# Three groups of three tiles in place of four groups: 0 to 2, 3 to 5, 6 to 8

## The chip, the cores and the metric

One core of one Trainium2 chip runs the whole kernel. The metric is device time in microseconds (us) of one launch; smaller is better. The engines are TensorE (PE for its matmuls, PEld for its weight loads), VectorE (DVE), ScalarE (ACT), GpSimd (POOL) and SyncE (SP), each with a program of its own; they meet only through semaphores. All plain transfers go through SP's queue, all gathers through POOL's.

## What is computed

One layer of a hybrid encoder over 1024 prompt tokens and 64 sample tokens, model width 1024, all in float32. Cut to what matters here:

```
h    = rmsnorm(x, g_attn)
p    = h @ w_in                            # 3608 projected columns, and 3 x 1024 gates
o    = [gated linear attention, forgetting attention over all earlier tokens,
        cross-attention into 256 memory tokens]
x    = x + (sum_b sigmoid(gate_b) * (o_b @ w_branch_b)) @ w_out
hb   = rmsnorm(x, g_ffn)
q    = hb @ peer_w_q;  s = q . sub_keys    # 8 heads, 2 sides, 128 keys
idx  = the 16 best of (16 best of side 1) + (16 best of side 2);  g = softmax of their scores
a    = gelu(u_tab[idx] . hb)               # 16 experts for each token and head
y    = x + sum (g * a) * v_tab[idx]
```

The memory keys and values (`mem_keys_values`) are computed once, and the product `peer_w_q . sub_keys` is folded once into one 1024 x 2048 matrix `rw`, so that a token's scores are `hb @ rw`.

## The kernel before

Tokens lie in nine tiles: tiles 0 to 7 are 128 prompt tokens each, tile 8 is the 64 sample tokens. The work of a tile has two halves.

The **front** of a group of tiles (`front_steps`) brings it from x to expert scores, and reads all dense weights once for the group, through two buffers `W` that alternate:

- `in_prep`: load x, norm, transpose into `hT_in` (the first projection waits for all tiles of the group).
- `in_unit(g, k, j)`: chunk k (of 8, 451 columns) of the projection for tile j of the group, 16 matmul instructions; stored to `proj` in DRAM.
- the mixer of each tile (`mix` steps 0 to 9, and in between the `fox` steps, one for each of 8 heads and two more; a tile with four or more earlier blocks has two sub-steps a head). Tile after tile: P and the scratch are single buffers. Sample tile 8 has `past` steps ahead.
- `gate(g, k, b)`: 24 units of 24 matmul instructions, all tokens of the group as the moving columns (128 to 384).
- `out`: the output projection, residual and second norm, tile by tile; each tile's transposes wait for its norm.
- `sco(g, k, j)`: score block k (of 4, 512 columns, that is two expert heads) for tile j, 16 matmul instructions of 512 columns, stored to `sc_sp`.

The **experts** of a tile: for each of 8 heads DVE picks the 16 best of two sides (`pick`, in four pieces) and then works in pairs of experts, 64 pairs a tile (32 for tile 8). Of each pair POOL issues two gathers of 128 rows of 8 KB out of `uv` (`gather`, L1815, into a ring of 8 slots, 3 pairs ahead), DVE takes the dot product with h (`dot`, L1700), ACT the gelu and weight (`weigh`), and the value rows are added either by PE with a diagonal matrix (L1181) or by DVE (`values`, L1716). `rows_apart` says which: beside an `in_unit`, `gate`, `out` or `sco` step both rows go to DVE, else one, and none in the last group.

`make_plan` writes one order for all engines, the list PLAN of (expert step, front steps beside it). The front of group 0 stands alone, then a step `start`, then the pairs of group g with the front steps of group g+1 spread evenly over them by the weights in `front_steps` (the last 16 pairs of a group have none). The pairs of the last group stand alone. The groups were

```
GROUPS = ([0], [1, 2], [3, 4, 5], [6, 7, 8])
```

so PLAN has four fronts, of 1, 2, 3 and 3 tiles. The entries of the front of group 0 also carry 23 steps `pre(e)`: e = 0 to 6 the memory keys and values, from e = 6 the 16 folds of `rw` (16 matmul instructions each, L1165, one PSUM tile `p_y`, evacuated in turn by ACT, L1388, and DVE, L1774). Before, pre(0) stands beside in_prep(0, 0), and pre(8) to pre(22) beside the mixer of tile 0. At one plan entry ACT and DVE do the expert step (here pre) first, PE and SP the front step first. pre(0) on ACT waits for ten loads.

Each fold is stored to `rw_sp` by a DMA of its own, out of two small buffers. `start` loads the scores of heads 0 and 1 of tile 0 after a wait for all score stores of the group (`scores_stored`), DVE picks the first head, and the first three pairs are gathered.

Of the kernel before, what the change touches and what calls it, by code (L numbers as in the profile page):

```python
# [43 lines left out]
GROUPS = ([0], [1, 2], [3, 4, 5], [6, 7, 8])  # L44
# [102 lines left out]
def make_plan():  # L147


    plan = [(None, [s]) for s, _ in front_steps(0)]  # L150
    for e in range(PRE_STEPS):
        at = e if e < 8 else e + 2
        plan[at] = (("pre", e), plan[at][1])
    plan.append((("start",), []))
    for g in range(len(GROUPS)):
        pairs = [("pair", i, r, q) for i in GROUPS[g] for r in range(HEADS) for q in range(pairs_of(i))]
        ahead = front_steps(g + 1) if g + 1 < len(GROUPS) else []
# [127 lines left out]
def layer(nc, c, t_in, outs, dram, ctx):  # L285
# [107 lines left out]
    wq = [rflat[:, 10240 + k * 1024:11264 + k * 1024] for k in range(3)]  # L393
    rw = [rcube(13312 + k * 1024, DT, NK) for k in range(2)]
# [129 lines left out]
    def _(sp):  # L524
        def load_item(k):
# [10 lines left out]
            elif kind == "sco":  # L536
                if g == 0 and n == 0:
                    for r in range(2):
                        sp.wait_ge(s_rw[r], 16 * HEADS)
# [23 lines left out]

        def in_prep(g, p):
            t0, n = first_of(g), len(GROUPS[g])
            if p == 0:
# [8 lines left out]
                open_run(("in", g, 0))  # L575
            elif p + 1 < n:
                sp.wait_ge(s_h, t0 + p)
                load_x(t0 + p + 1)
# [172 lines left out]
        def load_sc(n):  # L751
            i, r = ALL_HEADS[n]
            g = next(g for g in range(len(GROUPS)) if i in GROUPS[g])
            if r == 0 and i == first_of(g):
                scores_stored(g)
# [20 lines left out]
        def pre(e):  # L776
            if e == 0:
                sp.dma_start(m_x[:, :, :], t_in["mem"].rearrange("(a p) d -> p a d", p=128)).then_inc(s_pre, 16)
                for n in range(2):
                    sp.dma_start(m_w[n][:, :, :], t_in["w_kv"][:, n * 512:(n + 1) * 512].rearrange(  # L780
                        "(a p) n -> p a n", p=128)).then_inc(s_pkv, 16)
                for dst, src, n in ((m_g[:, :], t_in["mem_g_in"], D), (m_gk[:, :], t_in["mem_g_k"], MD),
                                    (wa2[:, :], t_in["gla_w_a2"][0], None), (ba_bc[:, :], t_in["gla_b_a"], 256),
                                    (go_bc[:, :], t_in["gla_g_out"], GDV), (bf_bc[:, :], t_in["fox_b_f"], FH),
                                    (gq_bc[:, :], t_in["fox_g_q"], FD), (gk_bc[:, :], t_in["fox_g_k"], FD),
                                    (gm_bc[:, :], t_in["mem_g_q"], MD)):
                    sp.dma_start(dst, src if n is None else src[0:1, :].broadcast_to([128, n])).then_inc(s_pre, 16)
# [13 lines left out]
            if r >= 1:  # L801
# [3 lines left out]
                sp.wait_ge(s_pe, e - 1)  # L805
# [1105 lines left out]
```

## Time and profile before

| what | us |
|---|---|
| median of 2 runs | 4309.84 |
| the two runs | 4307.49, 4312.18 |
| the profiled execution | 4316.36 |
| its span, first to last instruction | 4314.6 |

The profiled execution is one launch with the profiler on, 6.5 us above the median; around its span lie 1.8 us. Stretches below are in us from the span's start. Engine busy shares say little by themselves here, since the kernel goes through stages with different limits: read it stage by stage.

A row of the view of windows has, from the left: the stretch; its length; the busy time of PE, PEld, DVE, ACT and POOL, each with its count of instructions in brackets (on POOL these are the gathers, two for a pair); the granted clock of TensorE as a share of 2.4 GHz; the mean busy share of the DMA engines; and GB/s moved.

### The profile page before, as it was taken

Reading aid. Unit: us, or ns where it says so; the run is one execution under the profiler, and the core shown is the slowest. Engines: PE = TensorE matmul, PEld = TensorE weight load, DVE = VectorE, ACT = ScalarE, POOL = GpSimd, SP = SyncE. Lnnn points to the kernel's source line nnn. Section 1 sums busy time; section 2 is a strip of 40 time slices with the busy share of each in tenths; the row PEclk is TensorE's granted clock in tenths of the full one; section 3 lists DMA queues with packets and bytes.
Section 4 is the critical chain, followed back from the end, with each engine's and each line's share of the span. In section 5 each row is a group of like instructions: output and inputs, shape, how many; then the busy total and the mean of one; then the engine's idle time right before and its main releaser. Section 6 shows DMA issues by size and latency. Waiting matters only on the chain. (4 is left out here: it accounts for less than half of the span.)

```text
span 4314.6 us, 32736 instructions
## 1 busy us (share of the span) xinstructions
PE 3156.9 (73%) x9555; PEld 1655.2 (38%) x9555; DVE 3013.9 (70%) x6215; ACT 1514.2 (35%) x3513; POOL 1223.6 (28%) x1122
## 2 busy tenths in 40 slices
PE   5785866985967769977676767658867667777767
PEld 2572345831434445532232444325532222222222
DVE  0213665767877769868897887768868977667687
ACT  1211154423136645422322654434432233333333
POOL 0001111223321222323343222242323444444433
PEclk9897967986977789988798777669978899999999
DMA  4767856989986788989999888788979999999998
GB/s 166 268 222 288 355 191 229 378 335 392 410 319 226 277 313 353 388 321 419 372 412 378 301 305 322 271 334 354 401 303 408 401 414 421 421 415 412 408 372 370
DMA packets 277896, 1471.50 MB, mean 341 GB/s; under 512 B 40581, under 2 KB 91781, under 8 KB 127125
## 3 DMA queue, kind: packets, MB, share of 16 engines
q0 software_dynamic: 156672, 1140.92, 66.5%
q1 hardware_dynamic: 121044, 328.49, 20.4%
q8 instruction: 76, 1.25, 0.1%
q14 instruction: 104, 0.84, 0.1%
HBM read 1408.90 MB, written 60.40 MB: 341 GB/s over the span
## 5 line engine op out<-in xcount | busy, mean ns | idle before, releaser
L1815 POOL DMA_INDIRECT c_ring<-in_uv,l_idx x1088 | 1216.7, 1118 | 3067.6 <-DVE l_ysb L1716 1858.0
L1181 PE MATMUL c_p_y<-c_ring,l_diag 128*128 128x512 f32 (+1 forms) x2152 | 1234.0, 717 | 546.1 <-ACT l_diag L1355 537.5
L1700 DVE CUSTOM_DVE_ANT_0 c_ring<-c_ring,l_h_cur 128x1024 f32<-128x1024 f32 x1088 | 1302.4, 1220 | 353.9 <-DMA c_ring<-in_uv,l_idx 346.0
L1181 PEld LDWEIGHTS c_p_y<-c_ring,l_diag 128*128 128x128 f32 (+1 forms) x2152 | 432.3, 216 | 1207.2 <-ACT l_diag L1355 757.9
L1344 ACT ACTIVATE l_gel<-l_dots 128x2 f32<-128x2 f32 x544 | 110.7, 203 | 1730.7 <-DVE l_dots L1700 1729.4
L1716 DVE SCALAR_TENSOR_TENSOR l_ysb<-c_ring,l_wgt,l_ysb 128x1024 f32<-128x1024 f32 x550 | 705.0, 1282 | 15.1
L1344 ACT ACT_TABLE_LOAD x207 | 265.6, 1283 | 61.2 <-DVE l_dots L1700 57.8
L1347 ACT ACTIVATE l_wgt<-l_gel,l_gw 128x1 f32<-128x1 f32 x1088 | 261.3, 287 | 18.0
L874 PE MATMUL c_PB<-c_area 128*128 128x451 f32 (+1 forms) x576 | 227.0, 549 | 0.9 <-DMA c_area<-in_w_in 0.9
L874 PE MATMUL c_PC<-c_area 128*128 128x451 f32 (+1 forms) x576 | 223.1, 542 | 1.7 <-DMA c_area<-in_w_in 1.7
L1086 PE MATMUL c_PA<-c_area 128*128 128x128 f32 (+3 forms) x512 | 133.2, 417 | 86.4 <-DMA c_area<-hT_sp 58.0
L1355 ACT ACTIVATE l_diag<-c_ident,l_wgt 128x128 f32<-128x128 f32 x474 | 176.4, 397 | 11.3
L874 PEld LDWEIGHTS c_PB<-c_area 128*128 128x128 f32 (+1 forms) x576 | 106.9, 187 | 120.6 <-issue 117.6
L874 PEld LDWEIGHTS c_PC<-c_area 128*128 128x128 f32 (+1 forms) x576 | 105.1, 184 | 118.2 <-issue 114.5
L1086 PEld LDWEIGHTS c_PA<-c_area 128*128 128x128 f32 x512 | 94.4, 205 | 125.5 <-issue 93.9
L1131 PE MATMUL c_PA<-c_area 128*128 128x512 f32 (+1 forms) x288 | 134.0, 625 | 7.0 <-ACT c_area L1310 6.9
L1026 PE MATMUL c_PC<-c_ident,c_area 128*128 128x128 f32 (+2 forms) x328 | 65.6, 315 | 89.1 <-ACT c_area L1288 45.7
L1131 PE MATMUL c_PB<-c_area 128*128 128x512 f32 (+1 forms) x288 | 127.0, 597 | 2.4 <-DMA c_area<-rw_sp 2.4
L1086 PE MATMUL c_PC<-c_area 128*128 128x128 f32 (+3 forms) x512 | 124.9, 398 | 0.0
L1086 PE MATMUL c_PB<-c_area 128*128 128x128 f32 (+3 forms) x512 | 124.6, 397 | 0.0
L1114 PE MATMUL c_PA<-c_area 128*128 128x512 f32 (+1 forms) x192 | 93.5, 645 | 33.1 <-DMA c_area<-in_w_out 23.2
L1086 PEld LDWEIGHTS c_PC<-c_area 128*128 128x128 f32 x512 | 89.6, 194 | 34.8 <-issue 5.3
(275 smaller groups left out, 3628.4 us busy)
## 6 DMA issues: line engine op xcount, KB each, us to landing
c_area<-in_w_gb SPq DMA_DIRECT2D x32, 2304.0 KB, 11.7
c_area<-in_w_in SPq DMA_DIRECT2D x32, 1804.0 KB, 11.4
c_area<-rw_sp SPq DMA_DIRECT2D x16, 2048.0 KB, 11.9
c_ring<-in_uv,l_idx POOLq DMA_INDIRECT x1088, 10.4
c_area<-in_w_out SPq DMA_DIRECT2D x8, 2048.0 KB, 16.2
proj<-c_area SPq DMA_DIRECT2D x64, 225.5 KB, 7.6
c_area<-proj SPq DMA_DIRECT2D x8, 1288.0 KB, 5.7
c_area<-in_x_all SPq DMA_DIRECT2D x16, 512.0 KB, 17.2
```

The source lines that it names most:

```text
L874: ins = mm_(banks[2 + u % 4][:T, :PW], hT_in[:, dt, j * 128:j * 128 + T], w[:, dt * PW:(dt + 1) * PW], start=dt == 0, stop=dt == DT - 1)
L1026: ins = tr_(PC[:widths[b], (b % 4) * 128:(b % 4) * 128 + T], prob[h % 2][:T, b * 128:b * 128 + widths[b]], c.ident[:T, :T])
L1086: mm_(ps[:, 0:N], w[:, at:at + 128], g_hT[:, e, 0:N], start=e == 0, stop=e == DT - 1)
L1114: ins = mm_((PA, PB)[j % 2][:T, half * 512:(half + 1) * 512], mixT[:, dt, j * 128:j * 128 + T], w[:, dt * 512:(dt + 1) * 512], start=dt == ...
L1131: ins = mm_(banks[v % 4][:T, :], hT_out[:, dt, j * 128:j * 128 + T], w[:, dt * 512:(dt + 1) * 512], start=dt == 0, stop=dt == DT - 1)
L1181: ins = mm_(p_y[:T, e * 512:(e + 1) * 512], diag[:, j, :T], ring[:, j, D + e * 512:D + (e + 1) * 512], start=r == 0 and q == 0 and k == 0, ...
L1344: a_(gel[:, c0:c0 + PAIR], dots[:, c0:c0 + PAIR], ACT.Gelu).then_inc(s_ae, 1)
L1347: ins = nc.scalar.mul(wgt[:, c0 + k:c0 + k + 1], gel[:, c0 + k:c0 + k + 1], gw[:, head % 3, c0 + k:c0 + k + 1])
L1355: ins = nc.scalar.mul(diag[:, (n * PAIR + k) % RING, :T], unit[:, :T], wgt[:, c0 + k:c0 + k + 1])
L1700: ins = nc.vector.tensor_tensor_reduce(out=ring[:, j, 0:D], in0=ring[:, j, 0:D], in1=h_cur[i % 2][:, :], scale=1.0, scalar=0.0, op0=ALU.mu ...
L1716: nc.vector.scalar_tensor_tensor(out=y[:T, :], in0=ring[:T, j, D:2 * D], scalar=wgt[:T, col:col + 1], in1=y[:T, :], op0=ALU.mult, op1=ALU. ...
L1815: nc.gpsimd.indirect_dma_start(out=ring[:, j, :], out_offset=None, in_=t_in["uv"][:, :], in_offset=bass.IndirectOffsetOnAxis(ap=idx[:, hea ...
```

## The change

There are three groups of three tiles. The front of group 0 is now that of tiles 0, 1 and 2, and stands alone but for its last nine steps (`sco` blocks 1 to 3 of three tiles), which move beside the first pairs, ahead of the front of group 1. Tiles 3 to 5 and 6 to 8 form the same groups as before, and their pairs have the same front steps beside them as before.

Further: all pre steps go beside in_prep and in_unit, from the third plan entry on, so that tiles 0 and 1 are normed ahead of pre(0); the loads of pre(0) are issued by SP in in_prep(0, 0), behind the first weights. The folds of `rw` gather four at a time in a bigger buffer and are stored by 4 DMAs of whole rows in place of 16. `load_sc` waits, for each head, for the one score block that holds it, in place of all blocks of the group.

```
-GROUPS = ([0], [1, 2], [3, 4, 5], [6, 7, 8])
+GROUPS = ([0, 1, 2], [3, 4, 5], [6, 7, 8])
...
-    plan = [(None, [s]) for s, _ in front_steps(0)]
+    front = front_steps(0)
+    late = 3 * len(GROUPS[0])
+    first, rest = front[:-late], front[-late:]
+    plan = [(None, [s]) for s, _ in first]
     for e in range(PRE_STEPS):
-        at = e if e < 8 else e + 2
-        plan[at] = (("pre", e), plan[at][1])
+        plan[e + 2] = (("pre", e), plan[e + 2][1])
     plan.append((("start",), []))
...
-        ahead = front_steps(g + 1) if g + 1 < len(GROUPS) else []
+        ahead = (rest if g == 0 else []) + (front_steps(g + 1) if g + 1 < len(GROUPS) else [])
...
-    wq = [rflat[:, 10240 + k * 1024:11264 + k * 1024] for k in range(3)]
-    rw = [rcube(13312 + k * 1024, DT, NK) for k in range(2)]
+    wq = [rflat[:, at:at + 1024] for at in (14336, 15360, 5120)]
+    rw = [rcube(at, DT, 4 * NK) for at in (1024, 10240)]
+
+    def rw_place(r):
+        return rw[r // 4 % 2][:, :, r % 4 * NK:(r % 4 + 1) * NK]
...
+        def pre_loads():
+            sp.dma_start(m_x[:, :, :], t_in["mem"].rearrange("(a p) d -> p a d", p=128)).then_inc(s_pre, 16)
...
                 if n > 1:
                     load_x(t0 + 1)
                 open_run(("in", g, 0))
+                if g == 0:
+                    pre_loads()
             elif p + 1 < n:
                 sp.wait_ge(s_h, t0 + p)
                 load_x(t0 + p + 1)
...
         def load_sc(n):
             i, r = ALL_HEADS[n]
             g = next(g for g in range(len(GROUPS)) if i in GROUPS[g])
-            if r == 0 and i == first_of(g):
-                scores_stored(g)
+            v = sco_unit(g, r // 2, i - first_of(g))
+            sp.wait_ge(s_cput[v % 3], 16 * (v // 3 + 1))
...
-                sp.wait_ge(s_pe, e - 1)
-                dst = rw_sp[(r - 1) // 4].rearrange("p (a b) -> p a b", a=DT)
-                sp.dma_start(dst[:, :, ((r - 1) % 4) * 128:((r - 1) % 4 + 1) * 128], rw[(r - 1) % 2][:, :, :])\
-                    .then_inc(s_rw[(r - 1) % 2], 16)
+                if r % 4 == 0:
+                    sp.wait_ge(s_pe, e - 1)
+                    n = r // 4 - 1
+                    sp.dma_start(rw_sp[n], rw[n % 2][:, :, :].rearrange("p a b -> p (a b)")).then_inc(s_rw[n % 2], 16)
...
-                if r >= 2:
-                    act.wait_ge(s_rw[0], 16 * (r // 2))
-                nc.scalar.copy(rw[0][:, :, :], h3(p_y[:, :], DT)).then_inc(s_pe, 1)
+                if r >= 8:
+                    act.wait_ge(s_rw[r // 4 % 2], 16)
+                nc.scalar.copy(rw_place(r), h3(p_y[:, :], DT)).then_inc(s_pe, 1)
```

DVE's copy of the odd folds changes in the same way, and the wait on the stores of `rw` ahead of the first load of a score weight is for 2 stores of each buffer in place of 8.

## Rows read from the trace of the kernel before

**Rows 1.** Windows, one for each stage of the plan; columns as told above.

```profile
0.00:401.00 401.00, 266.80 (x1339) 191.44 (x1339) 68.88 (x170) 64.05 (x128) 9.31 (x31) 0.88 0.64 226
401.00:1050.00 649.00, 492.60 (x1630) 304.50 (x1630) 421.86 (x826) 226.76 (x476) 136.13 (x128) 0.82 0.81 314
1050.00:2090.00 1040.00, 803.13 (x2438) 436.46 (x2439) 811.06 (x1557) 417.67 (x857) 280.89 (x256) 0.85 0.87 339
2090.00:3473.00 1383.00, 981.29 (x2866) 497.84 (x2867) 1120.23 (x2192) 519.08 (x1153) 450.65 (x384) 0.81 0.90 351
3473.00:4315.00 842.00, 613.11 (x1284) 224.94 (x1282) 591.83 (x1473) 286.66 (x900) 346.57 (x324) 0.96 0.98 404
```

**Rows 2.** Windows inside the last two of these stages, columns as in rows 1.

```profile
2090.00:2340.00 250.00, 197.29 (x460) 84.38 (x461) 218.47 (x411) 63.11 (x176) 96.25 (x76) 0.87 0.98 394
2340.00:2881.00 541.00, 368.37 (x1346) 204.94 (x1344) 419.12 (x882) 262.59 (x539) 164.35 (x137) 0.74 0.83 307
2881.00:3153.00 272.00, 202.94 (x638) 128.27 (x637) 223.56 (x409) 112.51 (x216) 79.12 (x77) 0.87 0.92 370
...
3153.00:3473.00 320.00, 212.70 (x427) 80.24 (x426) 259.08 (x493) 80.88 (x222) 110.93 (x96) 0.83 0.93 373
3473.00:4130.00 657.00, 483.86 (x1015) 188.34 (x1014) 457.72 (x1119) 223.58 (x700) 276.66 (x257) 0.97 1.01 415
```

**Rows 3.** Windows inside the stage of tiles 1 and 2, columns as in rows 1.

```profile
1232.00:1586.00 354.00, 250.74 (x1033) 161.03 (x1033) 259.70 (x551) 205.18 (x390) 73.04 (x72) 0.75 0.73 264
1586.00:1817.00 231.00, 201.59 (x601) 115.97 (x602) 186.11 (x346) 101.44 (x178) 62.32 (x59) 0.93 0.91 362
1906.00:1990.00 84.00, 80.24 (x183) 35.27 (x184) 72.38 (x121) 16.42 (x49) 27.26 (x26) 0.98 1.00 401
```

**Rows 4.** Timeline of ACT at the start: start us, duration us, then the idle time before.

```profile
39.80 1.06 ACT L1364 ACTIVATE c_ring<-c_ring 128x1024 f32<-128x1024 f32 x1 [30.75 <-DMA c_gm_bc<-in_mem_g_q]
```

**Rows 5.** Timeline of PE in the front of group 0.

```profile
128.45 1.95 PE L1165 MATMUL c_p_y<-c_ring 128*128 128x128 f32 x16
...
137.71 6.33 PE L874 MATMUL c_PC<-c_area 128*128 128x451 f32 x16 [1.25 <-DMA c_area<-in_w_in]
...
154.44 0.38 PE L892 MATMUL c_PC<-c_ident,c_area 128*16 128x128 f32 x1 [5.11 <-DMA l_V<-proj]
...
246.33 3.75 PE L1086 MATMUL c_PA<-c_area 128*128 128x128 f32 x16 [11.09 <-DMA c_area<-hT_sp]
...
318.79 14.10 PE L1114 MATMUL c_PA<-c_area 128*128 128x512 f32 x32 [1.08 <-DVE c_area L1606]
...
341.73 2.05 PE L1131 MATMUL c_PA<-c_area 128*128 128x512 f32 x2 [1.19 <-ACT c_area L1310]
```

**Rows 6.** Timeline of DVE in the mixer of tile 0.

```profile
160.76 1.22 DVE L1774 COPY c_ring<-c_p_y 128x1024 f32<-128x1024 f32 x1 [2.81 <-DMA rw_sp<-c_ring]
...
195.99 0.29 DVE L1572 TENSOR_TENSOR c_PB<-c_PB,c_causal 128x128 f32<-128x128 f32 x1
...
228.47 0.29 DVE L1572 TENSOR_TENSOR c_PB<-c_PB,c_causal 128x128 f32<-128x128 f32 x1
...
230.21 0.30 DVE L1572 TENSOR_TENSOR c_PA<-c_PA,c_causal 128x128 f32<-128x128 f32 x1 [1.14 <-PE c_PA L1011]
```

**Rows 7.** The mixer of tile 0: its window, and the folds in it (PE by line).

```profile
154.00:236.00 82.00, 58.95 (x387) 53.29 (x387) 31.73 (x68) 32.01 (x67) 0.00 (x0) 0.78 0.68 220
```

```profile
L1165 PE MATMUL c_p_y<-c_ring 128*128 128x128 f32 x208 | 33.7, 329 | 17.7 <-ACT c_ring L1388 10.3 <-DVE c_ring L1774 7.4
```

**Rows 8.** One of three PSUM tiles' gate matmuls, 384 columns: min/median/max ns, first and last start.

```profile
L1086 PE MATMUL c_PB<-c_area x128: 486/486/487, 1622.1 to 1805.8; 128*128 128x384 f32 x128
```

**Rows 9.** Timeline of SP and DVE from the first scores to the first dot product.

```profile
383.38 0.80 SPq L756 DMA_DIRECT2D l_sc<-sc_sp  x2
```

```profile
385.70 0.29 DVE L1642 MAX8 l_v<-l_sc 128x8 f32<-128x128 f32 x1 [9.64 <-DMA l_sc<-sc_sp]
...
401.38 1.22 DVE L1700 CUSTOM_DVE_ANT_0 c_ring<-c_ring,l_h_cur 128x1024 f32<-128x1024 f32 x1 [6.11 <-DMA c_ring<-in_uv,l_idx]
```

More of the change, by code:

```diff
@@ L538, in load_item @@
                     for r in range(2):
-                        sp.wait_ge(s_rw[r], 16 * HEADS)
+                        sp.wait_ge(s_rw[r], 32)
                 sp.dma_start(w[:, 0:4096], rw_sp[n]).then_inc(s_w[k % 2], 16)
@@ L562, in load_x @@
             sp.dma_start(xt[t % 2][:width_of(t), :], t_in["x_all"][rows(t), :]).then_inc(s_x[t % 2], 16)
+        def pre_loads():
+            sp.dma_start(m_x[:, :, :], t_in["mem"].rearrange("(a p) d -> p a d", p=128)).then_inc(s_pre, 16)
+            for n in range(2):
+                sp.dma_start(m_w[n][:, :, :], t_in["w_kv"][:, n * 512:(n + 1) * 512].rearrange(
+                    "(a p) n -> p a n", p=128)).then_inc(s_pkv, 16)
+            for dst, src, n in ((m_g[:, :], t_in["mem_g_in"], D), (m_gk[:, :], t_in["mem_g_k"], MD),
+                                (wa2[:, :], t_in["gla_w_a2"][0], None), (ba_bc[:, :], t_in["gla_b_a"], 256),
+                                (go_bc[:, :], t_in["gla_g_out"], GDV), (bf_bc[:, :], t_in["fox_b_f"], FH),
+                                (gq_bc[:, :], t_in["fox_g_q"], FD), (gk_bc[:, :], t_in["fox_g_k"], FD),
+                                (gm_bc[:, :], t_in["mem_g_q"], MD)):
+                sp.dma_start(dst, src if n is None else src[0:1, :].broadcast_to([128, n])).then_inc(s_pre, 16)
         def in_prep(g, p):
@@ L776, in pre @@
         def pre(e):
[L777 to L787, printed above, removed]
             if e == 5:
@@ L1771, in pre @@
                 dve.wait_ge(s_pp, e - 1)
-                if r >= 2:
-                    dve.wait_ge(s_rw[1], 16 * (r // 2))
-                nc.vector.tensor_copy(rw[1][:, :, :], h3(p_y[:, :], DT)).then_inc(s_pe, 1)
+                if r >= 8:
+                    dve.wait_ge(s_rw[r // 4 % 2], 16)
+                nc.vector.tensor_copy(rw_place(r), h3(p_y[:, :], DT)).then_inc(s_pe, 1)
         def start():
```

## Prediction

> **What bounds the kernel now.** Read the stages first [rows 1]. The kernel is one order of work in which the gathers of the experts want to run all the time, and each front either stands alone or runs beside them. Three things are to be seen there. The first 401 us hold no gather but the first few (31 instructions on POOL, most of them constants): this is the bare front of one tile. The last stage holds experts alone and moves 404 GB/s. The three stages between move 314, 339 and 351 GB/s: no engine is full in them, and the memory isn't either. Then look inside the stages [rows 2, 3] and count pairs as half the gathers on POOL. Experts alone take 657 us for 128.5 pairs, 5.11 us a pair, at a DMA share of 1.01 [rows 2]; this is the floor of a pair. What a stretch takes above 5.11 us a pair I call its excess: the price that a front step has when it is laid beside experts. Last, the front of group 0 step by step [rows 4 to 7, 9], since that is what the change stretches.
>
> The excess of the stage of tiles 3 to 5 is 1383 - 192 x 5.11 = 402 us, that of tiles 1 and 2 is 1040 - 128 x 5.11 = 386 us [rows 1]; each has a front of three tiles beside it. Packing it into 128 pairs or spreading it over 192 makes hardly any difference. So a front of three tiles costs some 390 us beside experts, and this is the number against which the bare front must be weighed.
>
> **The sum.** The stages from tile 3 on keep their steps and their lengths, 1383 + 842 us. What changes is all that lies ahead: now 401 us of bare front, then 649 + 1040 us [rows 1]; then a longer bare front and one stage of 192 pairs.
>
> **The bare front.** (1) Its start. ACT begins at 39.80, when the last of ten small loads has landed, and only then norms tile 0 [rows 4]. In the new order tiles 0 and 1 are normed in that idle time. But the first projection waits for all three tiles. SP issues the load of tile 2 behind the whole of pre_loads, so it lands behind what ACT waits for at 39.80, and its norm comes after pre(0) on ACT and DVE, as tile 0's did. I take 1 us less; between 5 us less and 3 us more are possible, the latter for 0.5 MB more of x in the same queue. (2) Projections. Sixteen more units at 6.33 us [rows 5], 101 us, on a PE that is already back to back there. Fourteen folds that stood in the mixer move in, at 1.95 us [rows 5], 27 us; their evacuations (1.2 us on DVE) lie beside the next unit. If they did not, each would cost 1 to 2 us, 20 in all. The units now end at 144.0, and so at 144.0 - 1 + 101 + 27 = 271. (3) The way over DRAM from the last unit to the first mixer step takes 154.4 - 144.0 = 10.4 us [rows 5], unchanged: 281.5.
>
> (4) The mixers are the term that the trace doesn't show. Tile 0's took from 154.4 to 235.2, where PE fell idle before the gates [rows 5], 81 us, but with folds in its chain: 33.7 us of fold matmuls, and 17.7 us of idle PE just before them [rows 7]. Worked along the chain: up to the first head it took 42 us (154.4 to 196.0), of which four copies of folds on DVE, 1.22 us each, and one wait of 2.8 us for their store were 8 [rows 6]; that leaves 34. The heads: without a fold between, one step took 1.74 us (228.47 to 230.21) [rows 6]. I take 2.5, since the clock will be lower with no folds to fill PE: nine steps, 22. Then 4 us to the end. Tile 0 so costs 60 us; tiles 1 and 2 have one and two more blocks of keys in each step, 64 and 68. Bounds: 50 us a tile (all steps at 1.74 and no other loss) to 81 (as tile 0 now), 150 to 243 in all, by way of the same buffers one tile after the other. I take 192, nearer to the low end, as the folds really go. End: 473.5.
>
> (5) Gates. Idle PE before them is 11.1 us, for a reload of hT [rows 5]; three times the tokens make it some 2.6 more. The 24 units: a 451-column instruction takes 6.33/16 = 0.396 us, so 384 columns take 0.337, and 24 x 24 of them 194 us. Beside experts 21.6 units took 183.7 us [rows 8], 8.5 us each, 204 us in all, which bounds it. I take 191, at the pace of the steady instruction: 678. (6) Output. From its first matmul to the first score matmul it takes 318.8 to 341.7, 22.9 us a tile [rows 5]; since each tile's transposes wait for its norm ahead of the next tile's matmuls, three tiles take 69: 747. (7) Score block 0: the same shape as the two output units that took 14.1 [rows 5], 7.05 each, three of them 21: 768. (8) From there to the first dot product. DVE had evacuated the last score unit by 385.7 - 9.6 = 376.1; the load of the first scores waits for that unit's store to land and is issued at 383.4, and the first dot product runs at 401.4 [rows 9], 25 us in all. The store that is waited for is now two units older, so 7 us go and 18 stay; with 1 us for the evacuation, 787.
>
> The bare front grows by 787 - 401 = 386 us.
>
> **The stage of tiles 0 to 2.** 192 pairs at 5.11 are 981 us. Excess by parts: in_prep and in_unit 250 - 38 x 5.11 = 56 [rows 2]; the mixers 541 - 68.5 x 5.11 = 191 for 93 steps (three times 28, and 9 of the sample tile's past) [rows 2], 2.05 a step, or 354 - 36 x 5.11 = 170 for the 76 steps of tiles 3 to 5 when packed tighter [rows 3]. The new stage has just these 76 steps, at 1.4 a pair, where the former had 1.4 and the latter 2.1; so I take 76 x 2.05 = 156 and keep 170 as its upper end. Gates 272 - 38.5 x 5.11 = 75 at 320 columns [rows 2] and 231 - 29.5 x 5.11 = 80 at 384 [rows 3]; 78. Output, scores and the bare tail 320 - 48 x 5.11 = 75 [rows 2]. The nine score units that move in: twelve cost 84 - 13 x 5.11 = 18 [rows 3], so 14. Sum 379; the stage takes 1360. Bounds: by the weights in front_steps, 402 us for the 713 of tiles 6 to 8, the 764 of this stage would cost 431, hence 1412; below, 1320 if the score units and half the gates' excess go. The rows of score units and projections lie at a DMA share of 0.98 to 1.00, so the weights of the fourth front, which are no longer read, are in these numbers already: they are part of the excess that a stage less does not pay.
>
> It takes the place of 649 + 1040 = 1689: 329 us less. **Net +57 us.** The profiled execution of 4316.4 becomes 4373; it lay 6.5 above the median, so I predict 4367.
>
> **What costs nothing.** pre_loads moves ahead on SP, past tile 2's load (in (1)). SP's wait in load_sc: queued behind it are the next score stores and x loads, but a head is needed eight pairs, 41 us, after its load can be issued, and its block's store is no more than one step old; if that cover went, the price would be a landing each for three heads, some 10 us. The four big stores of folds lie on SP ahead of weights that are due only every 19 us. The ring and POOL's order stay.
>
> **A rule against the change.** PE's clock was 0.78 in the mixer of tile 0, with the folds' matmuls in it [rows 7], and PE's own share of it, 58.95 - 33.7 = 25 us, is the part that the clock stretches. The Trainium skill, "TensorE: Matmul & The Clock Gate", Part 4 (PE-mode transpose), says that transposes don't count as activity for the clock as matmuls do; a good part of the mixer is transposes. No run here shows them alone. By that rule the mixers would run at 1.2 GHz throughout: 25 x 0.78/0.5 = 39 us, 14 more a tile, and the sum would be +99 in place of +57: 4409, the first rival below.
>
> **Rivals.** *The open mixers keep their length* (slower). Place: between the last projection and the first gate. If each takes the 81 us of tile 0 now, they cost 243 and not 192, and the time is 4367 + 51 = 4418. It passes 2% from a mean of 74 us a tile. For it: no expert work fills these gaps, the clock falls, and a later tile has more keys to load, head by head, out of two buffers. Against it: over half of tile 0's time has folds in it that go elsewhere. *The thinner front hides in the experts* (faster). If beside 192 pairs only the mixers and the stretch from the output on kept an excess (156 + 75), the stage would take 1212 and the time be 4219. For it: score units and projections already run at a full DMA. Against it: the excess hardly fell from 128 to 192 pairs. *The early pick doesn't come early*: if the first pick still waited for all score blocks, nine units of 7.05 and the store's 7 us would stand bare, less the 14 that they cost beside experts: +56, 4423. The wait on one block's store speaks against it.
>
> **How the numbers follow.** The forecast 0.60, the open mixers 0.26, the front that hides 0.11, the late pick 0.03. Two per cent of the median are 86 us, about what a measurement of this kernel can tell from no change. The forecast lies within; the second and the fourth are slower by over 2%, the third is faster: 0.11, 0.60, 0.29. The range: the bounds of the mixers (150 to 243), the gates (to 204), the fold evacuations (20) and the stage (1320 to 1412) add to -82 and +136, that is 4285 to 4503; all at one end at once is unlikely, and with the slow rivals inside it I take 4280 to 4450.
>
> **What would show it.** The first dot product near 787, the last projection near 271, gates from 487 to 678 at a clock near 1.0; the stage up to tile 3's first pair 1360 long; after that 1383 and 842 as before, shifted by 57. Each of the mixers in the open between 60 and 68 us. Wrong it would be above all by the mixers' length, and by the excess of the new stage, if experts beside a front of three tiles pay less than both stages now show.

## The result, and the profile after

The changed kernel takes 4390.46 us (median of two runs, 4384.68 and 4396.24) against 4309.84: the ratio is 1.0187, with an interval of 1.0125 to 1.0249. That is 81 us more; 57 were predicted. The interval holds 2%, so two runs don't tell whether the loss is above or below it. The profiled execution is the one of 4396.24, with a span of 4394.5.

Windows of the changed kernel, columns as in rows 1: first its four stages (bare front, then tiles 0 to 2, 3 to 5 and the rest), then the steps of the bare front in order, then two stretches of the stage of tiles 0 to 2.

```profile
0.00:791.00 791.00, 615.09 (x2153) 380.71 (x2153) 144.63 (x309) 144.68 (x274) 9.16 (x31) 0.87 0.35 125
791.00:2170.00 1379.00, 985.43 (x2782) 505.91 (x2783) 1121.41 (x2177) 516.97 (x1146) 431.50 (x384) 0.84 0.92 362
2170.00:3552.00 1382.00, 977.95 (x2866) 496.79 (x2864) 1120.40 (x2191) 519.28 (x1153) 450.58 (x384) 0.81 0.90 351
3552.00:4394.00 842.00, 618.64 (x1284) 227.66 (x1284) 591.98 (x1473) 286.64 (x900) 353.48 (x324) 0.95 0.99 404
...
52.00:262.00 210.00, 207.08 (x725) 117.58 (x723) 21.44 (x28) 20.54 (x30) 0.00 (x0) 0.99 0.50 178
272.00:331.00 59.00, 37.52 (x179) 30.35 (x180) 24.11 (x61) 25.88 (x59) 0.00 (x0) 0.59 0.18 60
331.00:399.70 68.70, 44.27 (x221) 37.46 (x221) 25.18 (x61) 29.38 (x62) 0.00 (x0) 0.63 0.14 43
399.70:475.00 75.30, 52.06 (x245) 43.21 (x243) 26.25 (x61) 31.79 (x63) 0.00 (x0) 0.61 0.14 46
488.00:678.00 190.00, 188.12 (x577) 110.53 (x578) 22.23 (x40) 11.81 (x24) 0.00 (x0) 0.99 0.24 87
678.00:743.00 65.00, 49.44 (x121) 22.77 (x119) 8.02 (x9) 8.65 (x13) 0.00 (x0) 0.90 0.43 157
...
879.00:923.00 44.00, 12.13 (x32) 5.55 (x30) 19.75 (x40) 15.58 (x28) 7.72 (x8) 0.64 0.78 305
1549.00:1863.00 314.00, 240.46 (x660) 129.85 (x660) 254.74 (x484) 122.36 (x240) 97.88 (x88) 0.91 0.92 368
```

Against [rows 1]: the stages from tile 3 on are what they were, 1382 + 842 us. Ahead of them stood 401 + 649 + 1040 = 2090 us, now 791 + 1379 = 2170. So the bare front grew by 390 us and the work that goes beside pairs shrank by 310; the 80 between them is the whole difference of the two profiles. In the bare front only 9 us of POOL are seen and the DMA stands at 0.35; that is where the time now lies that no expert uses.

Timeline of PE in the bare front of the changed kernel.

```profile
52.69 7.20 PE L882 MATMUL c_PB<-c_area 128*128 128x451 f32 x16
...
272.36 0.38 PE L900 MATMUL c_PC<-c_ident,c_area 128*16 128x128 f32 x1 [10.64 <-DMA l_V<-proj]
...
331.16 0.27 PE L900 MATMUL c_PC<-c_ident,c_area 128*16 128x128 f32 x1
...
386.43 0.69 PE L1034 MATMUL c_PC<-c_ident,c_area 128*128 128x128 f32 x2 [0.70 <-ACT c_area L1296]
...
389.42 0.69 PE L1034 MATMUL c_PC<-c_ident,c_area 128*128 128x128 f32 x2 [0.70 <-ACT c_area L1296]
...
399.73 0.27 PE L900 MATMUL c_PC<-c_ident,c_area 128*16 128x128 f32 x1
...
453.25 0.90 PE L1034 MATMUL c_PC<-c_ident,c_area 128*128 128x128 f32 x3 [0.52 <-ACT c_area L1296]
...
457.12 0.90 PE L1034 MATMUL c_PC<-c_ident,c_area 128*128 128x128 f32 x3 [0.51 <-ACT c_area L1296]
...
488.05 2.26 PE L1094 MATMUL c_PA<-c_area 128*128 128x384 f32 x3 [13.42 <-DMA c_area<-hT_sp]
```

The first projection runs at 52.7, the mixers begin at 272.4, 331.2 and 399.7 (58.8 and 68.6 us apart, the third 75.3 up to 475), the gates at 488. L1034 opens a head: one step takes 2.99 us in tile 1 and 3.87 in tile 2. In tile 0, by the span of its eight heads, it is (327.3 - 312.5) / 7 = 2.11:

```profile
L1034 PE MATMUL c_PC<-c_ident,c_area x8: 473/476/478, 312.5 to 327.3; 128*128 128x128 f32 x8
```

The part of a mixer ahead of its heads, the scan, ends where DVE masks the scores of the first head. Timeline of DVE, the first mask of each tile:

```profile
311.37 0.29 DVE L1580 TENSOR_TENSOR c_PB<-c_PB,c_causal 128x128 f32<-128x128 f32 x1
...
370.14 0.29 DVE L1580 TENSOR_TENSOR c_PB<-c_PB,c_causal 128x128 f32<-128x128 f32 x1
...
437.07 0.29 DVE L1580 TENSOR_TENSOR c_PB<-c_PB,c_causal 128x128 f32<-128x128 f32 x1
```

So the scans take 39.0, 39.0 and 37.3 us, at a mean clock of 0.63, 0.72 and 0.72; from the first mask on the clock is 0.50 to 0.51.

Timelines of SP and DVE where the experts start:

```profile
766.09 0.32 SPq L545 DMA_DIRECT2D c_area<-rw_sp  x1
...
767.07 1.00 SPq L775 DMA_DIRECT2D l_sc<-sc_sp  x2
```

```profile
775.87 0.29 DVE L1650 MAX8 l_v<-l_sc 128x8 f32<-128x128 f32 x1 [15.95 <-DMA l_sc<-sc_sp]
...
791.38 1.23 DVE L1708 CUSTOM_DVE_ANT_0 c_ring<-c_ring,l_h_cur 128x1024 f32<-128x1024 f32 x1 [5.92 <-DMA c_ring<-in_uv,l_idx]
```

The scores' load is issued behind the first block alone, as intended, but it takes 8.8 us to the pick; before it took 2.3 [rows 9]. One microsecond ahead of it SP had issued 2 MB of weights for the score units that follow. Before, the last weights (1.8 MB) had been issued 8.0 us ahead, at 375.36:

```profile
375.36 0.33 SPq L533 DMA_DIRECT2D c_area<-in_w_in  x1
```

Other runs bear the distance out: 2.3 us in experiment 1, where 2 MB had been issued 8.9 us ahead, 7.9 us in experiment 2 with 1.8 MB 1.1 us ahead, 8.8 us in experiment 3 with 2 MB 1.0 us ahead. Where it is slow, a store of 0.25 MB was also issued 0.4 us ahead; no run tells the two apart.

One wait is new. The waits of SP's queue in the 20 us behind the score units that were moved beside pairs:

```profile
SPq L587 <- DMA sc_sp<-c_area: 11.3, 1, 11.3
```

L587 is in `in_prep`: before the next group's first load of x, SP waits until every score block of the last group is stored (`scores_stored`). Before, those stores had long landed; now the last of them was issued at 884.8, and the load of x follows at 896.6. PE stands idle for 21.8 us until 906.6, when the first transpose of tile 3's norm runs:

```profile
906.63 1.97 PE L868 MATMUL c_PA<-c_ident,c_area 128*128 128x128 f32 x8 [21.81 <-DVE c_area L1444]
```

### The profile page after: what moved, and what is told of

Its sections match the earlier page's. It is cut to its first block and busy times, and to the rows that moved or that the text cites. A ratio compares the mean times of both kernels' runs of the same rounds, so it can differ in the third digit from the quotient of the medians.

```text
span 4394.5 us, 31606 instructions
## 1 busy us (share of the span) xinstructions
PE 3197.1 (73%) x9083; PEld 1611.1 (37%) x9083; DVE 2978.4 (68%) x6149; ACT 1467.6 (33%) x3473; POOL 1244.7 (28%) x1122
## 5 line engine op out<-in xcount | busy, mean ns | idle before, releaser
L1823 POOL DMA_INDIRECT c_ring<-in_uv,l_idx x1088 | 1237.8, 1138 | 3126.3 <-DVE l_ysb L1724 1566.2
L1189 PE MATMUL c_p_y<-c_ring,l_diag 128*128 128x512 f32 (+1 forms) x2256 | 1278.4, 710 | 676.4 <-ACT l_diag L1363 664.9
L1189 PEld LDWEIGHTS c_p_y<-c_ring,l_diag 128*128 128x128 f32 (+1 forms) x2256 | 445.6, 212 | 1354.6 <-ACT l_diag L1363 887.0
L1724 DVE SCALAR_TENSOR_TENSOR l_ysb<-c_ring,l_wgt,l_ysb 128x1024 f32<-128x1024 f32 x524 | 672.5, 1283 | 12.7
L1363 ACT ACTIVATE l_diag<-c_ident,l_wgt 128x128 f32<-128x128 f32 x500 | 186.8, 398 | 12.1
L1094 PE MATMUL c_PA<-c_area 128*128 128x384 f32 (+1 forms) x384 | 129.6, 493 | 69.7 <-issue 56.3
L1034 PE MATMUL c_PC<-c_ident,c_area 128*128 128x128 f32 (+2 forms) x328 | 69.7, 330 | 106.5 <-ACT c_area L1296 63.7
L1094 PEld LDWEIGHTS c_PA<-c_area 128*128 128x128 f32 x384 | 78.1, 204 | 124.6 <-issue 86.4
L1094 PE MATMUL c_PC<-c_area 128*128 128x384 f32 (+1 forms) x384 | 123.4, 475 | 0.0
L1094 PE MATMUL c_PB<-c_area 128*128 128x384 f32 (+1 forms) x384 | 121.9, 471 | 0.0
L1034 PEld LDWEIGHTS c_PC<-c_ident,c_area 128*128 128x128 f32 (+2 forms) x328 | 45.6, 169 | 166.9 <-ACT c_area L1296 79.3
```

The lines of the kernel that those rows point to most:

```text
L1034: ins = tr_(PC[:widths[b], (b % 4) * 128:(b % 4) * 128 + T], prob[h % 2][:T, b * 128:b * 128 + widths[b]], c.ident[:T, :T])
L1094: mm_(ps[:, 0:N], w[:, at:at + 128], g_hT[:, e, 0:N], start=e == 0, stop=e == DT - 1)
L1189: ins = mm_(p_y[:T, e * 512:(e + 1) * 512], diag[:, j, :T], ring[:, j, D + e * 512:D + (e + 1) * 512], start=r == 0 and q == 0 and k == 0, ...
L1363: ins = nc.scalar.mul(diag[:, (n * PAIR + k) % RING, :T], unit[:, :T], wgt[:, c0 + k:c0 + k + 1])
L1724: nc.vector.scalar_tensor_tensor(out=y[:T, :], in0=ring[:T, j, D:2 * D], scalar=wgt[:T, col:col + 1], in1=y[:T, :], op0=ALU.mult, op1=ALU. ...
L1823: nc.gpsimd.indirect_dma_start(out=ring[:, j, :], out_offset=None, in_=t_in["uv"][:, :], in_offset=bass.IndirectOffsetOnAxis(ap=idx[:, hea ...
```

## The experiments

Theory throughout: the time is set by the trade that the prediction priced, bare front against excess, and the side changes (norms, folds, early pick) are a gain. The stages' excess below is always their length less 5.11 us a pair; a stage runs from the first dot product of its first pair to that of the next stage, and pairs are counted by the plan. Experiments 2 to 5, 7, 8 and the three groups with a weight of 8 are single executions. The stage of tiles 0 to 2 is the same program in the changed kernel and in experiments 3 to 5 and took 1378.4, 1370.4, 1377.6 and 1374.7 us, so differences of up to some 8 us in one stage mean nothing.

**1. The old groups with all the rest of the change.**

```
-GROUPS = ([0, 1, 2], [3, 4, 5], [6, 7, 8])
+GROUPS = ([0], [1, 2], [3, 4, 5], [6, 7, 8])
```

> The changed kernel with the old four groups (0; 1, 2; 3 to 5; 6 to 8); the early norm, the folds stored four at a time, the pick from the first score block and the late score blocks (here three units of tile 0) all stay. My theory: the loss is the trade of a longer bare front (+390 us) against one front less beside experts (-310), and the other parts are small gains. Then this kernel is a little faster than the one before: in the bare front the 10 us wait for a fold store in the mixer, 7 us of the wait for the last score store and some 20 us of score units go, so the first dot product comes near 360 in place of 401, the stage of tile 0 grows by about 10, and the total is 4275 to 4295, ratio 0.992 to 0.997. Rival: the loss sits in the other parts (order of loads, late scores, waits of load_sc); then this kernel is as slow as the changed one, 4360 or more, ratio above 1.01.

Measured: 4281.16 us, ratio 0.9944 (0.9929 to 0.996). Its windows by stage, columns as in rows 1, and its first projection:

```profile
0.00:351.00 351.00, 253.10 (x1307) 185.12 (x1307) 68.29 (x169) 63.50 (x127) 10.00 (x31) 0.88 0.66 242
351.00:1018.00 667.00, 504.03 (x1666) 312.74 (x1666) 421.63 (x827) 222.52 (x474) 136.30 (x127) 0.82 0.80 314
1018.00:2057.00 1039.00, 805.87 (x2437) 435.46 (x2437) 810.94 (x1556) 417.33 (x857) 279.73 (x256) 0.84 0.87 339
2057.00:3435.00 1378.00, 973.78 (x2866) 496.41 (x2867) 1120.73 (x2193) 519.22 (x1154) 448.38 (x384) 0.82 0.90 352
...
```

```profile
18.90 15.13 PE L882 MATMUL c_PB<-c_area 128*128 128x451 f32 x32 [1.19 <-ACT c_area L1222]
```

The bare front is 50 us shorter than before, the stage behind it 18 us longer, the rest within 6 us [rows 1]. So the side changes gain 26 us (the kernel before took 4307.51 in the same comparison), and the grouping alone loses 4390 - 4281 = 109. With one tile in the group the early norm does pay: the first projection stands at 18.9 where it stood at 52.0 before, and the mixer begins at 133.6 in place of 154.4. The longer stage of tile 0 has the wait shown above in it: its `in_prep` takes 35.4 us for one pair where it took 12.7, and PE stands idle for 22.7 of them.

**2. No early pick**: all score units stay in the bare front.

```
-    first, rest = front[:-late], front[-late:]
+    first, rest = front, []
```

> The changed kernel with all twelve score units ahead of the start, none beside the first pairs. My theory (a step in the bare front costs its own length, beside experts a fraction): nine units of 7.05 us stand bare, 63 us, and the first dot product moves from 791 to some 855 to 860; the stage of tiles 0 to 2 loses the 16 us that the nine units cost there: total +45 to +55, some 4440 to 4450. Rival: the early pick is worth little, since the first pairs beside nine score units and their weights go slowly: total within 15 us of the changed kernel.

Measured: 4431.45, 41 above the changed kernel, a little less than the 45 to 55 that I expected. The first dot product comes at 845.2, 54 later, and the stage behind it is 27 shorter (1351.5). So nine score units beside pairs cost 27, not 14: 16 in their own stretch and 17 in the `in_prep` behind them (44.0 us for three pairs, 27.1 here), where the wait of SP shown above lies, less 6 by which the other steps of the stage, with 14 pairs more beside them here, came out longer. The stage after it was 7 us longer here (1389.6); the same stage took 1376 to 1384 us in the changed kernel and in experiments 3 to 5.

**3. Norms not first**: the pre steps from the first plan entry on.

```
-        plan[e + 2] = (("pre", e), plan[e + 2][1])
+        plan[e] = (("pre", e), plan[e][1])
```

> The changed kernel with the pre steps from the first plan entry on, so that tile 0's norm stands behind pre(0) again. My theory: the first projection waits for all three tiles, so the norm ahead of pre(0) saves next to nothing: first projection at 53 to 56 in place of 52.5, total within 5 us. Rival: the early norm is what starts the front early: first projection at 60 or later, total +8 or more.

Measured: 4388.72, first dot product 791.6: no difference that a single run shows. Timeline of PE in this kernel:

```profile
57.21 13.90 PE L1158 MATMUL c_p_y<-c_ring 128*128 128x512 f32 x32
70.95 6.23 PE L882 MATMUL c_PB<-c_area 128*128 128x451 f32 x16
```

The first projection moves to 71.0, as late as the rival had it, but because 13.9 us of other matmuls now stand ahead of it on PE. They have to run in any case: the last projection ends at 262.5, against 261.7, and the total stays, as my theory had it. With three tiles in the group the order of the norms is worth nothing here.

**4 and 5. Is it the clock that makes the open mixers long?** The granted clock in them is 0.59 to 0.63. Dummy matmuls (128x128, two instructions each) into an unused accumulator, after each mixer step: four after every step, and then one after a `mix` step and two after a `fox` step (a head).

```
+        def warm(t, count):
+            if t >= len(GROUPS[0]):
+                return
...
+            for e in range(count):
+                mm_(p_y[:, e * 128:(e + 1) * 128], c.ident[:, :], c.upto[:, :], start=True, stop=True)
...
+            mix(t, k)
+            warm(t, 4)
...
+            fox(t, k, sub)
+            warm(t, 4)
```

> The changed kernel with four needless 128 x 128 matmuls (8 instructions) behind each mixer step of the bare tiles 0 to 2, into the PSUM tile that nobody reads then. The three mixers took 203 us in the open at a granted clock of 0.60 to 0.62, with PE busy 134 us of it. If the clock sets their length, it rises to 0.9 or more and PE's own work shrinks: 203 becomes 155 to 175 us. If latency between engines sets it, the mixers keep 195 us or more, or grow by the added matmuls (60 steps of about 1 us). The rest of the kernel keeps its lengths in both cases.

> As the run with four needless matmuls behind each mixer step (mixers 199 us in place of 203 at a clock of 0.79 to 0.83; there a head step of tile 1 took 2.33 us in place of 2.99, of which 1.1 were the added matmuls), but with one behind each mix step and two behind each fox step. If the clock sets the chain of a head step, it falls to 1.8 to 2.2 us and the three mixers to 175 to 190. If the added work only fills waits and the clock does not hold with so little of it, the mixers stay at 195 or more.

Measured: 4380.71 and 4391.01. With four dummies the clock rises, and the mixers take 60.0 + 67.5 + 72.0 = 199.5 against 203; windows of the three mixers, columns as in rows 1:

```profile
268.00:328.00 60.00, 52.19 (x337) 45.92 (x338) 24.10 (x61) 27.21 (x61) 0.00 (x0) 0.79 0.18 61
328.00:395.50 67.50, 55.56 (x383) 49.82 (x382) 25.17 (x61) 29.61 (x63) 0.00 (x0) 0.82 0.14 44
395.50:467.50 72.00, 59.35 (x396) 52.40 (x395) 26.24 (x61) 30.03 (x61) 0.00 (x0) 0.83 0.15 48
```

With fewer they take 57 + 65 + 77 = 199, at a mean clock of 0.65 to 0.74. So the rival of both expectations held: 195 us or more. But in this kernel the clock changes in the middle of tile 1's heads, which tells more than the sums. Windows on either side of that moment, and the timeline of PE there (L1034 is the first work of a head, L1201 the dummies):

```profile
364.00:384.00 20.00, 14.76 (x67) 13.96 (x68) 4.86 (x13) 5.25 (x17) 0.00 (x0) 0.50 0.31 108
384.00:396.00 12.00, 9.14 (x72) 8.03 (x71) 3.85 (x8) 6.80 (x14) 0.00 (x0) 1.00 0.04 14
```

```profile
375.01 0.64 PE L1034 MATMUL c_PC<-c_ident,c_area 128*128 128x128 f32 x2
...
378.01 0.64 PE L1034 MATMUL c_PC<-c_ident,c_area 128*128 128x128 f32 x2
...
383.95 0.42 PE L1034 MATMUL c_PC<-c_ident,c_area 128*128 128x128 f32 x2
385.05 0.66 PE L1201 MATMUL c_p_y<-c_upto,c_ident 128*128 128x128 f32 x4
386.27 0.44 PE L1034 MATMUL c_PC<-c_ident,c_area 128*128 128x128 f32 x2 [0.56 <-ACT c_area L1314]
```

At the lower level a head takes 3.00 us, at the upper one 2.32, and there PE waits 0.56 us for ACT, so that the dummies are not what sets it. In the changed kernel, with no dummies, they took 2.99 each. So the clock is worth 0.67 us a head here, some 5 us over a tile's eight heads. It is PE's part that shrinks: from a head's first work to the mask on DVE it is 1.58 us in the changed kernel and 0.92 here at the upper level; from the mask to the next head, over DVE and ACT, it is 1.41 at either. Tile 0 shows the same without dummies: 2.11 us at 0.50, 1.74 at 1.00 in the kernel before [rows 6]. With four dummies the heads of the three tiles took 1.76, 2.33 and 2.89 us at the upper level, against 2.11, 2.99 and 3.87; over eight heads each that is 16 us. The three mixers together got only 3 us shorter: not all of their heads ran at the upper level, and the dummies' 1.1 us stands behind every step; how that splits was not measured. The clock's share of the scan steps stays open, since no run had them at the upper level throughout without other matmuls in their chain.

One more window of the run with fewer dummies, over five heads of tile 2, bears on why the clock is low:

```profile
441.40:461.60 20.20, 20.20 (x87) 19.30 (x86) 4.41 (x11) 5.74 (x15) 0.00 (x0) 0.50 0.04 11
```

PE shows no idle time in it, and the granted clock stays at the lower level. So gaps between PE's instructions alone don't explain the lower level.

**6. A denser packing**: three tiles beside tile 0's 64 pairs.

```
-GROUPS = ([0, 1, 2], [3, 4, 5], [6, 7, 8])
+GROUPS = ([0], [1, 2, 3], [4, 5, 6], [7, 8])
```

> Four groups again, but 0; 1 to 3; 4 to 6; 7 and 8, with the other parts of the change kept, as in the run with the old groups (4281 us, first dot product at 351). It lays a front of three tiles beside the 64 pairs of tile 0. In the runs so far a front of three tiles has an excess of 385 to 409 us beside 128 as beside 192 pairs, one of two tiles 341 beside 64. My theory: the excess belongs to the front and not to its packing; then tile 0's stage takes 327 + 390 to 420, the next 981 + 400, the third (front of tiles 7 and 8) 981 + 300, the last 96 pairs 490 + 20: total 4240 to 4290. Rival: three tiles beside 64 pairs are too dense, the engines fill up, and the stage takes the length of a bare front (600 us without the pre steps) plus the pairs' 327: an excess of 500 or more, total 4340 or more.

Measured: 4408.08, ratio 1.0233 (1.0216 to 1.025). Windows of its first two stages behind the bare front, columns as in rows 1:

```profile
351.00:1270.00 919.00, 710.35 (x2154) 402.96 (x2155) 464.82 (x901) 273.35 (x554) 132.29 (x128) 0.83 0.64 239
1270.00:2629.00 1359.00, 972.65 (x2774) 501.16 (x2773) 1117.27 (x2175) 526.05 (x1154) 424.59 (x384) 0.83 0.91 360
```

The excess is 919 - 64 x 5.11 = 592 us: the rival held, and my theory of a fixed price fell. A front of three tiles costs 592 beside 64 pairs, 385 beside 128 and about 400 beside 192 [rows 1]: the price is flat only once there are pairs enough.

**7. A thinner mixer**: a mixer step weighs 5 and not 3 in the planner, so it gets more pairs beside it and the projections, gates and scores fewer.

```
-        steps += [(s, 3.0) for s in mixer_steps(t)]
+        steps += [(s, 5.0) for s in mixer_steps(t)]
```

> The changed kernel with a weight of 5 in place of 3 for each mixer step in the plan, so that beside the pairs the mixers are spread at some 1.0 steps a pair in place of 1.4, and the other front steps closer. My theory (each mixer step has its own price of some 1.9 us, wherever it stands): the stages of tiles 0 to 2 and 3 to 5 keep their lengths within 15 us each, total 4370 to 4410. Rival: a mixer step costs because more than one falls on a pair; spread, the mixers' excess of 140 and 190 us falls by a third, total 4340 or less.

Measured: 4324.68, 66 us below the changed kernel. Windows of its stages of tiles 0 to 2 and 3 to 5, columns as in rows 1:

```profile
786.00:2135.00 1349.00, 990.32 (x2777) 503.43 (x2777) 1121.07 (x2177) 523.93 (x1152) 433.11 (x384) 0.85 0.94 370
2135.00:3481.00 1346.00, 972.60 (x2865) 493.43 (x2865) 1118.71 (x2192) 522.22 (x1157) 455.43 (x384) 0.82 0.92 360
```

The excess falls from 397 to 368 and from 401 to 365. The mixers of tiles 3 to 5 stand beside 73 pairs in place of 53, and their excess falls from 140 to 114. The other steps, packed tighter, cost no more in sum: output and scores 84 for 72, but gates 86 for 94, projections 43 for 47 and `in_prep` 23 for 29. So the rival held here too: at 192 pairs the price was not at its floor; the pairs lay beside the wrong steps.

**8. Lighter weights** in the front beside tiles 0 to 2.

```
-                sp.dma_start(w[:, 0:GATE_COLS], t_in["w_gb"][n]).then_inc(s_w[k % 2], 16)
+                cols = 512 if g == 1 else GATE_COLS
+                sp.dma_start(w[:, 0:cols], t_in["w_gb"][n][:, 0:cols]).then_inc(s_w[k % 2], 16)
```

The loads of the output's and scores' weights are cut in the same way.

> The changed kernel with only the first 512 columns of each gate, output and score weight loaded for the front of tiles 3 to 5 (the rest of the buffers keeps old numbers, so the values of these tiles are not the reference's). 27.5 MB less are read in the stage of tiles 0 to 2, at 415 GB/s 66 us of transfer. If the transfers of weights set the price of these steps, the stage of 1378 us falls by 45 to 66, and then one front less is worth some 100 us by its weights alone. If PE, DVE and waits set it, the stage falls by less than 20.

Measured: 4348.47. The stage takes 1345.9 us, 32.5 less: 14 of it in the gates, 8 in the output, 6 in the scores and the tail, and 4 in the projections, whose weights are not lighter. That lies between the two outcomes that I expected and is half of the time that the missing bytes take on a full DMA. So about half of the weights' transfer may stand on the path and half lie in gaps; this one run doesn't show where.

**9 to 12. The two findings together.** The old groups with a mixer weight of 5 everywhere; with 8; the three groups with 8; and the old groups with 5 only for the last front, the one that has 192 pairs. The edit of the last:

```
-GROUPS = ([0, 1, 2], [3, 4, 5], [6, 7, 8])
+GROUPS = ([0], [1, 2], [3, 4, 5], [6, 7, 8])
...
-        steps += [(s, 3.0) for s in mixer_steps(t)]
+        steps += [(s, 5.0 if g == len(GROUPS) - 1 else 3.0) for s in mixer_steps(t)]
```

> The old four groups, the other parts of the change, and a weight of 5 in place of 3 for a mixer step. With three groups the same weight took 29 and 36 us from the two stages with fronts; with the old groups 3 alone the kernel took 4281. The finding that a mixer step gets cheaper when spread gives here: the stage of tiles 3 to 5 some 35 us shorter (1377 to 1342), that of tiles 1 and 2 by 20 to 30, that of tile 0 by 0 to 20: total 4195 to 4230, ratio 0.975 to 0.982. If it was not the spread but something of three groups, the total stays within 10 us of 4281.

> The same with a weight of 8. If the price of a mixer step goes on falling with the spread, the stages lose another 10 to 25 us each and the total is 4150 to 4200. If the gain is used up when one step stands beside a pair, and the projections and gates, now packed closer, begin to cost more (a front of three tiles beside 64 pairs had an excess of 592 us), the total is no lower than with a weight of 5.

> The changed kernel with a weight of 8 for a mixer step (5 gave 4325). Its stages have 192 pairs for each front, so there is more room to spread than in the old groups. If the price goes on falling, the two stages lose 15 to 40 us more each: 4250 to 4295. If it is used up, 4315 to 4340.

> The old four groups with the other parts of the change, and the weight of 5 for mixer steps in the front of tiles 6 to 8 alone, which has 192 pairs beside it. With 5 everywhere that stage fell from 1377 to 1345, while the two stages with fewer pairs rose by 28 and 14. If spread pays only where pairs are left over, this kernel keeps the first two stages at 668 and 1039 and the third at 1345: total 4245 to 4255, ratio 0.985 to 0.988, the fastest of all. If the gain came from something else in that kernel, it stays at 4275 to 4285.

Measured: 4284.64 with 5 everywhere (ratio 0.9937, 0.9921 to 0.9953), 4322.89 with 8 (1.0029, 1.0016 to 1.0041), 4333.02 for the three groups with 8, and 4245.1 with 5 in the last front alone (0.9861, 0.9837 to 0.9885). Windows of the three stages behind the bare front, columns as in rows 1, with 5 everywhere:

```profile
353.00:1050.00 697.00, 515.50 (x1671) 313.49 (x1672) 416.03 (x823) 224.51 (x479) 133.71 (x128) 0.82 0.79 301
1050.00:2102.00 1052.00, 814.83 (x2453) 440.60 (x2451) 804.62 (x1551) 421.33 (x862) 271.50 (x256) 0.84 0.86 334
2102.00:3447.00 1345.00, 974.71 (x2866) 494.07 (x2867) 1119.35 (x2193) 522.06 (x1157) 459.56 (x384) 0.82 0.93 361
```

and with 5 in the last front alone:

```profile
355.00:1024.00 669.00, 502.57 (x1667) 313.46 (x1667) 422.28 (x828) 222.86 (x474) 134.85 (x128) 0.82 0.80 313
1024.00:2064.00 1040.00, 802.88 (x2437) 434.58 (x2437) 810.92 (x1555) 416.92 (x856) 279.82 (x256) 0.84 0.87 338
2064.00:3402.00 1338.00, 967.63 (x2867) 489.45 (x2868) 1119.56 (x2193) 521.88 (x1157) 463.22 (x384) 0.83 0.93 363
```

My expectation that the thinner mixer would pay in every stage fell: with 64 pairs it costs 29 us, with 128 it costs 14, with 192 it gives 33, each against the stage of experiment 1. A weight of 8 gives nothing on top: in the old groups the three stages take 700, 1067 and 1359 us, each longer than with 5, and in the three groups 1341 and 1361 against 1349 and 1346. Used only where it pays, with 5, it gives 40 in the last of the three stages and makes, as expected, the fastest version of all, 62 us below the kernel before in the same comparison (4307.17). The wait of SP in `in_prep` is still in that version: 35.3 us for one pair.

## Why the prediction was right, point by point

**The trade.** The sum named the two sides and their signs: the bare front +386 (measured +390), the work beside pairs -329 (measured -310). Experiment 1 shows that the grouping is what loses, and the profile that nothing moved from tile 3 on. The 23 us between 4367 and 4390 are 4 from the front and 18 from the stage of tiles 0 to 2, which took 1378 and not 1360, but for rounding. That the front came so near is in part luck: by the terms below the units ended 9 us early, the mixers took 11 more and the output 4 less, and score block 0 and the load behind it 8 more.

**The bare front, by its terms.** The start at 52.7 lay in its bounds: 0.7 us later than the 52.0 before, where I took 1 earlier. The units ended at 261.7 and not 271. The rows give an instruction's modelled length, which overlaps the next one: from start to start a unit takes 6.07 us and not 6.33, a fold 1.78 and not 1.95, which is 4.2 us for sixteen units and 2.4 for fourteen folds; and PE waits 2.6 us in all where it waited 7.2 before. The mixers took 203 and not 192, and the term that was mis-sized is the one ahead of the heads: of the 42 us there I put 8 down to the folds and kept 34, but without folds the scans took 39.0, 39.0 and 37.3, 13 more in all. How much of that is the lower clock (0.63 to 0.72 there, 0.85 before) is not shown. The heads with the end came out at 87 in all against 90, by errors that cancel: a head at 2.5 us was too much for tile 0 (2.11), and a further block of keys costs 0.88 us in every head (2.11, 2.99, 3.87), 7 us a tile where I took 4. So tile 0 came out at 58.8 (60), tile 1 at 68.6 (64) and tile 2 at 75.3 (68). The rival of mixers that keep their 81 us each is refuted. The gates' 190 us at 0.99 (191 predicted) and the output's 65 (69) held. Score block 0 took 24 and not 21. The last term, from the scores to the first dot product, was 5 us short: the load of the first scores takes 8.8 us and not 2.3, as it does in each run that issues a large load 1 us ahead of it.

**The clock.** The open mixers did run near the lower level, 0.59 to 0.63, as the rule of the Trainium skill ("TensorE: Matmul & The Clock Gate", Part 4, PE-mode transpose) would have it. The trace agrees in the heads, at 0.50 throughout, but the scans ran at 0.63 to 0.72, at the upper level for a part of the time. In experiment 5 heads without a gap on PE stayed at 0.50 too, so gaps alone don't explain it; that it is the transposes is not shown. What it costs was taken too high: 39 us of PE work at 1.2 GHz in place of 25, all of it on the path, gave 14 us a tile. The heads show 0.67 us each in tile 1, 5 over the tile, since part of the step is ACT's and DVE's. The rule's sum, 4409, is 19 us above the result where the forecast is 23 below, but that is luck: it wants mixers 42 us longer than I took them and they were 11 longer, while most of the gap lies in the stage of tiles 0 to 2, which the rule doesn't touch.

**The stage of tiles 0 to 2.** Its excess was 397 against 379. The score units cost 16 (14), the output, scores and tail 72 (75): right. The mixers cost 140 and not 156: they took 1.84 us a step beside pairs and not the 2.05 of the stage that has the front of tiles 6 to 8. `in_prep` and the projections cost 76 and not 56. That is the step that failed and that makes the stage's miss: under "What costs nothing" I looked at SP's wait in `load_sc` and priced what is queued behind it, but not the other wait on the same stores, `scores_stored` in `in_prep`, which no longer had them far behind. It took 11.3 us on SP and left PE idle for 21.8; experiment 2, without score units ahead of it, has the same `in_prep` 17 us shorter. The gates cost 94 and not 78, so that mixers and gates together cost the 234 that I took for them. With lighter weights (experiment 8) the gates cost 14 less; why they cost more here than in the stages of [rows 2, 3] stays open. In experiment 7 the same units of 384 columns cost 86 beside 36 pairs, in experiment 6 those of tiles 4 to 6 cost 82 beside 45. Such parts are good to a pair or so, 5 us: counted by gathers, as I did in the prediction, `in_prep` and projections cost 71, mixers 142, gates 89, and output, scores and tail 77. The lower bound of the stage, 1320, was mis-added: without the score units' 14 and half of the gates' 78, 1360 becomes 1307; the result lies far above both.

**The hidden assumption.** "Packing it into 128 pairs or spreading it over 192 makes hardly any difference" was true of the two rows and false as a law. It let me price a front of three tiles at some 390, and that number held for this change only because its stage, too, has 192 pairs and the same planner's weights. Experiment 6 (592 beside 64 pairs) and 7 (368 and 365 with other weights) break it at both ends. The rival of the thinner front (-148 us in the stage of tiles 0 to 2) had a true core: 29 us could be had in that stage, and 66 in the whole kernel, but by giving the mixers pairs, which the change doesn't do.

## What to carry to other kernels

Price a regrouping as bare time against excess, and read the excess from stages with the same density of pairs; two stages that agree don't make a constant. When work is moved ahead of something, look for every wait on what it leaves behind, also in the step after it and on the queue that issues the loads, not only for the wait that the change edits. When a stretch has more cover than it needs, see which steps lie beside it: giving the long chains (here the mixers) more of the cover, and the steady ones less, gained 29 to 40 us a stage where there was some to spare and lost 14 and 29 where there was not, and more of the same gained nothing further.

## What the runs showed of the hardware

The price of TensorE's clock in a chain with other engines: from the lower level (0.50) to the upper (1.00) a head of tile 1 went from 3.00 to 2.32 us, a factor of 1.29 and not 2, because ACT and DVE hold 1.41 us of it at either level. PE without idle time for 20.2 us, in heads with transposes and small matmuls, kept the lower level (experiment 5). And two loads of 128 KB of scores took 8.8 us to their use when 2 MB (and a store of 0.25 MB) had been issued on the same queue 1 us earlier or less, 2.3 us when the last large load was 8 us or more ahead.
